# A decoder layer on eight cores: mixer products and attention's out-projection later in the order, w_in in single blocks, first loads staggered, softmax normalisation on ScalarE

## The diff under test

Orders: a mixer tile's products come 3 us later in nominal time and its pooling product 2.8 us later, attention's out-projection 5.2 us later, the transposes of the mixer's keys 0.8 us later. Banks: the keys' transposes move from bank 5 to 3, and the first six tiles' transposes of probabilities from bank 5 to 4. Weights: `w_in` is stored and loaded in 22 blocks of 512 KB per half into four buffers, where it was 11 blocks of 1 MB in two. First loads: x tiles 4 to 7 are issued after tile 2 has landed, and the second to fourth block of `w_in` behind them; ScalarE executes one small Silu at the start; VectorE takes two of the first four copies of transposed x. Attention: the softmax normalisation is four activations on ScalarE (one a head, with the reciprocal as scale), where it was one VectorE multiplication, and the cast of the third layer norm's rows moves from ScalarE to GpSimd.

```diff
         return M0 + WIN + TILE * (g - 16) + 21.0 + 1.8 * nh
-    return t_a(g - 32) + 14.8 + 1.8 * nh
+    return t_a(g - 32) + 20.0 + 1.8 * nh
 def t_res(g, nh):
...
         ("g", 2, 53.0), ("v", 2, 54.9), ("v", 3, 56.8), ("g", 3, 58.7)]
-T_KT = (36.2, 39.2)
+T_KT = (37.0, 40.0)
...
         for hp in range(2):
-            plan.append((t_w(u) + T_KT[hp], 5, ("kT", u, hp)))
+            plan.append((t_w(u) + T_KT[hp], 3, ("kT", u, hp)))
     for i in range(NT):
...
         plan.append((b + 4.6, 3, ("pm", 2 * i + 1)))
-        plan.append((b + 2.0, 4, ("o", i)))
-        plan.append((b + 3.0, 2, ("pool", i)))
+        plan.append((b + 5.0, 4, ("o", i)))
+        plan.append((b + 5.8, 2, ("pool", i)))
         plan.append((b + 17.0, 5, ("on", i)))
...
             plan.append((t_a(i) + 1.75 * hp, hp, ("as", i, hp)))
-        plan.append((t_a(i) + 12.0, 5 if i < 6 else 4, ("et", i)))
+        plan.append((t_a(i) + 12.0, 4, ("et", i)))
     count = [0] * 8
...
     mem_d = din("mem", [NMEM, D])
-    wf_in_d = [din("wf1_in", [11, 128, KC * 512]), din("wf2_in", [11, 128, KC * 512])]
+    wf_in_d = [din("wf1_in", [JC, 128, KC * 256]), din("wf2_in", [JC, 128, KC * 256])]
     wf_out_d = [din("wf1_out", [128, JC * D]), din("wf2_out", [128, JC * D])]
...
         mhalf = A.f32(4)
+        warm = A.f32(4)
         cols = A.f32(NCOLS)
...
         A = Alloc(P_WI, P_S)
-        wi = [A.bf16(KC, 512), A.bf16(KC, 512)]
+        wi = [A.bf16(KC, 256) for _ in range(4)]
         sg = [A.f32(TG), A.f32(TG)]
...
             if 32 <= g < 48:
-                e.wait_ge(sem("ln_nb_act"), g - 31)
+                e.wait_ge(sem("ln_nb_pool"), g - 31)
             elif g < 48:
...
                     e.tensor_copy(nb[n % 2], z).then_inc(sem("ln_nb"), 1)
-        def ln_nb_act(e):
+        def ln_nb_pool(e):
             for n, g in enumerate(SEQ):
...
                     nb_free(e, n)
-                    e.activation(nb[n % 2], zt[n % 4], AF.Identity).then_inc(sem("ln_nb_act"), 1)
+                    e.tensor_copy(nb[n % 2], zt[n % 4]).then_inc(sem("ln_nb_pool"), 1)
         def ln_tr_pe(e):
...
         def x_load_pool(e):
             for tt in range(4, NT):
-                yield -98.0 + tt if tt < 8 else t_x(tt) - 25.0
+                yield -98.0 + tt + 0.25 if tt < 8 else t_x(tt) - 25.0
+                if tt == 4:
+
+                    e.wait_ge(sem("z_load2"), 16)
                 if tt >= 8:
...
         def x_xt_act(e):
             for tt in range(NT):
+                if tt in (0, 2):
+                    continue
                 yield t_x(tt) + 1.0
...
                 e.activation(XT[:, :, tt * 128:(tt + 1) * 128], bank_bf16(key, KC), AF.Identity).then_inc(free(key), 1)
+        def x_xt_dve(e):
+            for tt in (0, 2):
+                yield t_x(tt) + 1.0
+                key = ("x", tt)
+                e.wait_ge(full(key), after(key))
+                e.tensor_copy(XT[:, :, tt * 128:(tt + 1) * 128], bank_bf16(key, KC)).then_inc(free(key), 1)
+
         def ffn_a_pe(e, f):
...
                     j, tg = step(s)
-                    ld = half * 11 + s // 4
-                    w = wi[ld % 2]
-                    c0 = (j % 2) * 128
+                    ld = half * JC + j
+                    w = wi[ld % 4]
                     t0 = half * 1024 + tg * TG
...
                                 xt_done(e, 32 + t)
-                    e.wait_ge(sem(f"f{f}_wi{ld % 2}"), 16 * (ld // 2 + 1))
+                    e.wait_ge(sem(f"f{f}_wi{ld % 4}"), 16 * (ld // 4 + 1))
                     key = ("gate", f, half, s)
                     bank_free(e, key)
-                    mm_chain(e, ps(key), [(w[:, k, c0:c0 + 128], XT[:, k, tok]) for k in range(KC)]).then_inc(full(key), 1)
+                    mm_chain(e, ps(key), [(w[:, k, 0:128], XT[:, k, tok]) for k in range(KC)]).then_inc(full(key), 1)
                     yield t_ffn(f, half, s) + 1.73
...
                     bank_free(e, key)
-                    mm_chain(e, ps(key), [(w[:, k, 256 + c0:256 + c0 + 128], XT[:, k, tok]) for k in range(KC)]).then_inc(
+                    mm_chain(e, ps(key), [(w[:, k, 128:256], XT[:, k, tok]) for k in range(KC)]).then_inc(
                         full(key), 1)
         def ffn_silu_act(e, f):
...
         def ffn_wi_pool(e, f):
-            for ld in range(22):
-                half, jj = ld // 11, ld % 11
-                if ld < 2:
-                    yield F_AT[f] + ((-112.0, -101.0) if f == 0 else (-60.0, -59.0))[ld]
+            for ld in range(2 * JC):
+                if ld < 4:
+                    yield F_AT[f] + ((-112.0, -97.0, -93.5, -91.5) if f == 0 else (-60.0, -59.0, -58.0, -57.0))[ld]
                     if f == 1:
...
                 else:
-                    ph, pj = (ld - 2) // 11, (ld - 2) % 11
-                    yield t_ffn(f, ph, 4 * pj + 3) + 3.5
-                    key = ("up", f, ph, 4 * pj + 3)
+
+                    ph, pj = (ld - 4) // JC, (ld - 4) % JC
+                    s1 = 4 * (pj // 2) + 2 + pj % 2
+                    yield t_ffn(f, ph, s1) + 3.5
+                    key = ("up", f, ph, s1)
                     e.wait_ge(full(key), after(key))
-                e.dma_start(out=wi[ld % 2].rearrange("p k n -> p (k n)").rearrange("p (r e) -> p r e", e=2048),
-                            in_=wf_in_d[f][jj].rearrange("p (r e) -> p r e", e=2048)).then_inc(sem(f"f{f}_wi{ld % 2}"), 16)
+                e.dma_start(out=wi[ld % 4].rearrange("p k n -> p (k n)"), in_=wf_in_d[f][ld % JC]).then_inc(
+                    sem(f"f{f}_wi{ld % 4}"), 16)
         def ffn_wo_pool(e, f):
...
             e.tensor_copy(identB, identF).then_inc(sem("ident"), 1)
-            e.memset(mhalf, -0.5)
+            e.memset(mhalf, -0.5).then_inc(sem("mhalf"), 1)
             e.memset(scanmask, 1.0).then_inc(sem("konst"), 1)
...
         def const_act(e):
+            yield -99.0
+            e.wait_ge(sem("mhalf"), 1)
+            e.activation(warm, mhalf, AF.Silu)
             yield F_AT[0] + 20.0
...
                 o = ps(key)
-                yield t_tile(i) + 2.0
+                yield t_tile(i) + 5.0
                 e.wait_ge(free(("sc", i)), after(("sc", i)))
...
                 for c in range(2):
-                    yield t_tile(i) + (2.3, 7.8)[c]
+                    yield t_tile(i) + (5.2, 8.2)[c]
                     kc = 2 * i + c
...
         def mix_osq_act(e):
             for i in range(NT):
-                yield t_tile(i) + 8.6
+                yield t_tile(i) + 9.0
                 key = ("o", i)
...
         def mix_pool_pe(e):
             for i in range(NT):
-                yield t_tile(i) + 3.0
+                yield t_tile(i) + 5.8
                 key = ("pool", i)
...
         def mix_pool_act(e):
             for i in range(NT):
-                yield t_tile(i) + 3.8
+                yield t_tile(i) + 6.6
                 key = ("pool", i)
...
                         ins.then_inc(free(key), 1)
-        def att_norm_dve(e):
+        def att_rec_dve(e):
             for i in range(NT):
...
                 e.reciprocal(a[:, 12:16], a[:, 8:12]).then_inc(sem("a_rec"), 1)
-                yield t_a(i) + 7.1
-                e.wait_ge(sem("a_rec"), i + 1)
-                e.tensor_tensor(E16[i % 2], E16[i % 2], a[:, 12:16].unsqueeze(2).to_broadcast([128, 4, NMEM]), ALU.mult).then_inc(
-                    sem("a_nrm"), 1)
+
+        def att_norm_act(e):
+            for i in range(NT):
+                a = astat[i % 2]
+                for h in range(4):
+                    yield t_a(i) + 7.4 + 0.6 * h
+                    e.wait_ge(sem("a_rec"), i + 1)
+                    ins = e.activation(E16[i % 2][:, h, :], E16[i % 2][:, h, :], AF.Identity, scale=a[:, 12 + h:13 + h])
+                ins.then_inc(sem("a_nrm"), 1)
         def att_et_pe(e):
...
         def _(e):
-            weave(ln_load_act(e), const_act(e), x_xt_act(e), ln_nb_act(e), ffn_silu_act(e, 0), ln_xt_act(e), prep_act(e),
+            weave(ln_load_act(e), const_act(e), x_xt_act(e), ffn_silu_act(e, 0), ln_xt_act(e), prep_act(e),
                   mix_proj_act(e), mix_log_act(e), mix_exp_act(e), mix_kt_act(e), mix_osq_act(e), mix_on_act(e), mix_pool_act(e),
-                  att_exp_act(e), att_et_act(e), ffn_silu_act(e, 1))
+                  att_exp_act(e), att_norm_act(e), att_et_act(e), ffn_silu_act(e, 1))
         @block.vector
         def _(e):
-            weave(const_dve(e), x_cast_dve(e), ffn_h_dve(e, 0), ln_res_dve(e), ln_mom_dve(e), ln_norm_dve(e),
+            weave(const_dve(e), x_cast_dve(e), x_xt_dve(e), ffn_h_dve(e, 0), ln_res_dve(e), ln_mom_dve(e), ln_norm_dve(e),
                   mix_cum_dve(e), mix_kd_dve(e), mix_qd_dve(e), mix_mask_dve(e), mix_state_dve(e), mix_on_dve(e),
-                  att_max_dve(e), att_norm_dve(e), ffn_h_dve(e, 1))
+                  att_max_dve(e), att_rec_dve(e), ffn_h_dve(e, 1))
         @block.gpsimd
         def _(e):
```

(9 more changed lines are left out.)

## What the kernel has to compute

```python
def _swiglu(h, w_in, w_out):
    gate, up = jnp.split(h @ w_in, 2, axis=-1)
    return (jax.nn.silu(gate) * up) @ w_out

def _parallel_mixer(h, w_in, lb, gnorm, pool_w, pool_scale, w_out):
    q, f, i, g, v = jnp.split(h @ w_in, [512, 1024, 1536, 2048], axis=-1)
    q = jax.nn.silu(q);  forget = lb + (1.0 - lb) * jax.nn.sigmoid(f)
    # per head of 128, in chunks of 64 tokens:
    #   o = (decayed causal scores) @ i + (q * exp(cum)) @ state
    #   state = exp(last) * state + (k * exp(last - cum))^T @ i,  k = 1 - forget
    o = _hgrn2_chunk_scan(heads(q), heads(1.0 - forget), heads(i), heads(jnp.log(forget)))
    o = o * lax.rsqrt(jnp.mean(jnp.square(o), -1, keepdims=True) + RMS_EPS) * gnorm * jax.nn.silu(g)
    p = _causal_multiscale_pool(v, pool_w, pool_scale)   # trailing means over 2, 4, 8, 16 tokens
    return jnp.concatenate([o, p], axis=-1) @ w_out

def _memory_attention(h, mem, wq, wk, wv, wo):           # 4 heads of 256, 256 memory tokens
    s = jnp.einsum('bshd,bmhd->bhsm', h @ wq, mem @ wk) * (256 ** -0.5)
    p = jax.nn.softmax(s, axis=-1)
    return jnp.einsum('bhsm,bmhd->bshd', p, mem @ wv) @ wo

# x is (8, 2048, 1024) float32, D_FF = 2816, ALPHA = 2 ** 0.25
h = _layernorm(ALPHA * h + 0.5 * _swiglu(h, w_ffn1_in, w_ffn1_out), ln1_g, ln1_b)
h = _layernorm(ALPHA * h + _parallel_mixer(h, ...), ln2_g, ln2_b)
h = _layernorm(ALPHA * h + _memory_attention(h, mem, ...), ln3_g, ln3_b)
h = _layernorm(ALPHA * h + 0.5 * _swiglu(h, w_ffn2_in, w_ffn2_out), ln4_g, ln4_b)
```

## Baseline

| what | value |
|---|---|
| time | 1482.81 us |
| the profiled execution | 1484.59 us, span of its slowest core (core 3) 1483.0 us |
| spans of the eight cores | 1466.6 to 1483.0 us |
| busy: TensorE / VectorE / ScalarE / GpSimd | 1368.1 / 641.8 / 396.6 / 180.0 us |
| share of the 16 DMA engines' span: weights' queue / other queue | 30.9% / 16.2% |
| L374, matmul chains | 6016 matmuls, 1301.0 us busy |
| L1321, softmax normalisation, VectorE | 16 times, mean 1226 ns, 19.6 us busy |
| L512, cast of the normalised rows, ScalarE | 16 times, mean 1057 ns, 16.9 us busy |
| L1339, evacuation of the transposed probabilities, ScalarE | 16 times, mean 1020 ns |

### Profiler output for the unedited kernel

One profiled execution on the slowest core, in us unless ns is written; L12 is line 12 of the kernel. 1 busy time (PEld: TensorE's weight loads), 2 busy tenths in 40 slices (PEclk: granted clock), 3 DMA queues, 4 the chain that ended last, 5 costly groups with the idle time before them and its releaser, 6 DMA issues.

```text
span 1483.0 us, 22099 instructions; the slowest of 8 cores (1466.6 to 1483.0 us)
## 1 busy us (share of the span) xinstructions
PE 1368.1 (92%) x7184; PEld 655.3 (44%) x7184; DVE 641.8 (43%) x913; ACT 396.6 (27%) x766; POOL 180.0 (12%) x341
## 2 busy tenths in 40 slices
PE   4989999999999989899998788779999999999997
PEld 2434444554444444444444333334444444444443
DVE  1311144411113552768676778686122254212255
ACT  2112211232221135645544244344211000111100
POOL 1321100100000011323222220110000000000000
PEclk9999999999999999999999899999999999999999
DMA  7699774456758434021216336953544332443121
GB/s 142 100 175 143 125 155 119 107 107 124 139 127 163 141 88 113 29 73 60 69 55 183 120 105 153 209 145 111 108 81 86 61 111 114 86 82 65 26 101 70
DMA packets 37533, 162.00 MB, mean 109 GB/s; under 512 B 3888, under 2 KB 7984, under 8 KB 28464
## 3 DMA queue, kind: packets, MB, share of 16 engines
q0 software_dynamic: 11664, 77.08, 30.9%
q1 hardware_dynamic: 25472, 82.46, 16.2%
q10 hardware_dynamic: 288, 1.05, 0.3%
HBM read 198.25 MB, written 39.39 MB: 160 GB/s over the span
## 4 chain that ended last, share of the span: by engine, by line
PE 82%; DMA 7%; issue 3%; ACT 3%; DVE 3%; POOL 1%; SPq 0%; DVEq 0%; ACTq 0%; POOLq 0%
PE ps L374 78%; DMA arena<-resid 3%; PE ps L382 2%; DMA arena<-wf_in 1%; DMA arena<-x 1%; DMA resid<-arena 1%; DVE arena L495 1%; ACT arena L532 1%; ACT arena L1339 1%; DVE arena L499 1%; PE ps L1159 1%; ACT arena L976 0%; DVE arena L1284 0%; PE ps L1103 0%; ACT arena L1173 0%
## 5 line engine op out<-in xcount | busy, mean ns | idle before, releaser
L374 PE MATMUL ps<-arena 128*128 128x512 bf16 (+2 forms) x6016 | 1301.0, 376 | 47.7 <-ACT arena L1339 26.3
L374 PEld LDWEIGHTS ps<-arena 128*128 128x128 bf16 x6016 | 579.0, 99 | 716.1 <-issue 83.7
L624 DVE SCALAR_TENSOR_TENSOR arena<-arena,ps 128x512 bf16<-128x512 f32 x176 | 120.9, 687 | 502.7 <-PE ps L374 502.6
L610 ACT ACTIVATE arena<-ps 128x512 f32<-128x512 f32 x176 | 105.0, 596 | 470.0 <-PE ps L374 470.0
L451 DVE SCALAR_TENSOR_TENSOR arena<-arena,ps 128x512 f32<-128x512 f32 x128 | 87.6, 684 | 150.4 <-PE ps L374 136.5
L495 DVE SCALAR_TENSOR_TENSOR arena<-arena 128x1024 f32<-128x1024 f32 x64 | 82.2, 1284 | 52.1 <-POOL arena L484 52.1
L382 PE MATMUL ps<-arena 128*128 128x128 bf16 x784 | 64.6, 228 | 38.5 <-DVE arena L551 18.8
L469 DVE BATCH_NORM_STATS2 arena<-arena 128x6 f32<-128x512 f32 x128 | 88.5, 692 | 13.6 <-DVE arena L451 13.2
L653 POOL DMA_DIRECT2D arena<-wf_in x44 | 24.1, 547 | 538.7 <-PE ps L374 512.6
L499 DVE SCALAR_TENSOR_TENSOR arena<-arena 128x1024 f32<-128x1024 f32 x64 | 81.9, 1280 | 4.4 <-DVE arena L495 4.4
L382 PEld LDWEIGHTS ps<-arena 128*128 128x128 bf16 x784 | 54.2, 102 | 58.3 <-issue 42.5
(11 more groups left out here) (95 smaller groups left out, 482.8 us busy)
## 6 DMA issues: line engine op xcount, KB each, us to landing
arena<-wf_in POOLq DMA_DIRECT2D x44, 1024.0 KB, 10.4
resid<-arena SPq DMA_DIRECT2D x48, 512.0 KB, 3.5
arena<-resid SPq DMA_DIRECT2D x48, 512.0 KB, 5.0
arena<-wf_out POOLq DMA_DIRECT2D x6, 1536.0 KB, 18.0
out<-arena SPq DMA_DIRECT2D x16, 512.0 KB, 2.7
arena<-x SPq DMA_DIRECT2D x14, 512.0 KB, 4.8
arena<-lngb SPq DMA_DIRECT2D x8, 512.0 KB, 14.6
arena<-wmi POOLq DMA_DIRECT2D x4, 1024.0 KB, 22.2
```

The source lines that it names most:

```text
L374: ins = e.matmul(out, l, r, start=(i == 0), stop=(i == n - 1))
L610: e.activation(sg[n % 2], ps(key), AF.Silu).then_inc(free(key), 1)
L624: e.scalar_tensor_tensor(H[:, j, tg * TG:(tg + 1) * TG], sg[n % 2], 0.5, ps(uk), ALU.mult, ALU.mult).then_inc(free(uk), 1)
```

## Timing with the edit

Slower: a run takes 0.61% more time than it did.

The change made the kernel slightly slower: 1491.91 us against 1482.58 us for the kernel before, each the median of ten runs. The ratio is 1.0061, 95% interval [1.0048, 1.0074], so 9 us were lost. Four of the ten executions of each kernel, slower by 5 to 16% with cores of one die at a lower granted clock, are left out of the ratio. The profiled execution of the kernel after has spans of 1477.8 to 1489.6 us, the slowest being core 4's; the granted clock of its cores is 0.974 to 0.977, where it was 0.978 to 0.983.

What follows compares the result with a forecast made beforehand. TensorE, busy 1368 of 1483 us, was taken to bound the kernel. Terms of 15 + 18 + 8 + 4 + 3 + 5 - 10 = 43 us off 1482.8 gave 1440 us, 8 times in 10 between 1415 and 1468.

Steps and rivals of the forecast that it cites:

- The masked scores' product: 15 us to be taken back: Mixer: three more microseconds of other work go ahead of the products that wait 17.8 us for masked scores; 15 us won.
- 18 us for the out-projection: Attention: out-projection, waiting 26.3 us for the transposed probabilities' evacuation, moves 5.2 us later; 18 us won.
- 8 for the bank: Transposes wait 18.4 us for the layer norm's evacuation of their PSUM bank; moving some to other banks wins 8 us.
- 10 for the price: Attention: four more ScalarE activations a tile, a longer chain to the transposes and a slower GpSimd cast; 10 us lost.
- w_in and the start: 4 and 3 us: Four smaller buffers remove the 5.4 us wait for w_in, winning 4; at the kernel's start, x landing earlier wins 3.
- the first term: Weight loads: the one 5.4 us wait for w_in should go with four smaller buffers; 4 us won.
- The clock: 5 us to come back: Between 820 and 960 us, lower granted clock costs about 12 us extra; fewer gaps perhaps return half, 5 us.
- The way to the other side: Mixer and attention: later products delay state recurrence and third layer norm, each tile losing about 1 us net; 1486 us.

## Afterwards

### Why the prediction was wrong

The prediction was 1440 us, faster by 43, with a range from 1415 to 1468. The kernel took 1491.91 us, slower by 9, with a ratio of 1.0061 [1.0048, 1.0074].

**The main cause** is one constant. In the mixer, the product of the second chunk's queries with the state (the second-chunk product) moved from +7.8 to +8.2 in nominal time. The list of the changes, which says that a tile's products come 3 us later, holds for the masked scores' and the first-chunk product and not for this one. The nominal time is only a place in TensorE's queue, and between those two places stand the second half of the out-projection in fifteen of the sixteen tiles and a projection of the next unit in nine: 24 chains of 8 matmuls, 1.73 us each, 41.5 us. With that number alone put back, the changed kernel took 1451.05 us, a ratio of 0.9797 [0.9781, 0.9814]; that is 39 us, and inside the predicted range. With that number alone changed in the old kernel, its ratio was 1.0283 [1.0166, 1.0399]; on its four cores with a granted clock of 0.97 the mixer's stage, from the first tile's scores to the last's, took 297.2 to 298.6 us instead of 263.2 to 268.2, about 32 us more. The product starts a chain that four engines share: squares on ScalarE, root and gate on GpSimd, gated output on VectorE, and behind it in VectorE's queue the layer norm, the mask and the state addition that the next tile's products on TensorE need. In the changed kernel one turn of it took 19.3 us between the second-chunk products of the seventh and the eighth tile, against 17.3 in the old one and 16.1 with the constant put back. VectorE stood 50.4 us waiting for GpSimd's gate where it had stood 11.8, and TensorE stood 34.4 us before the state's update product of a tile's second chunk, for which VectorE's state addition has to free the bank. The stage grew from 267.4 to 294.3 us.

**The masked scores' product: 15 us to be taken back.** This is the step that failed. The wait of 17.8 us before that product did vanish, but all the mixer's moves together cost 33 us: with all of them put back the changed kernel took 1457.73 us, a ratio of 0.9841 [0.9822, 0.986] against 1.0061. The prediction took the mixer's moves as some 3 us of other work put in front of the waiting product, and asked only which wait they remove. It did not ask what starts behind the moved products. The move that mattered was the smallest, 0.4 us, and the prediction did not mention it. The other moves of the mixer helped, by less than half of the 15: with the second-chunk product back at its old place, keeping the rest later won 0.0044, about 6.5 us (an estimated 3 to 10 by the intervals), against putting the whole order back (0.9797 against 0.9841). The old order has 20.8 us of waiting for the masked scores; the new one has none there, but 17.9 us before the state's update product, which now stands ahead of them.

**Attention: 18 us for the out-projection and 8 for the bank, less 10 for the price.** The net of 16 us was about right. With attention's part alone the old kernel became 14 us faster, a ratio of 0.9906 [0.9889, 0.9923]; in the changed kernel the time from the last tile's scores to the end fell by 14.2 us. TensorE's 26.3 us before the out-projection are gone, and 10.8 us before the next scores are new, for banks that ScalarE's exponentials free; that is the size of the price. The four activations took 497 ns each, 27.6 us in all, where 30 were reckoned from the exponentials' 472 ns, and the cast took 1091 ns on GpSimd against 1057 on ScalarE.

**w_in and the start: 4 and 3 us.** The sum agrees in size with what could be measured, but the wait for w_in did not go as the first term has it. The old kernel with attention's part took 0.9906 and the changed kernel with the mixer's old order took 0.9841; they differ by the w_in blocks, the first loads and the bank of the keys' transposes, 9.6 us together, give or take 4 by the intervals. TensorE's waits for w_in still add up to 5.4 us, now in four pieces: one of them, 2.5 us, is at the start, at 30 us, where the second block was indeed queued behind x. The single old wait of 5.4 us, at 104 us, is down to 2.9 us in three. The three parts were not run apart, so what each is worth stays open.

**The clock: 5 us to come back.** Between 860 and 960 us the granted clock did rise from 0.91 to 0.95. Between 820 and 860 us it stayed at 0.83. Reckoned as the prediction did, 28.6 and 83.9 us of matmuls at these clocks cost an estimated 9 us extra instead of 12, so 3 us came back and not 5; with the second-chunk product at its old place the two stretches had 0.87 and 1.00. The clock was lower in the mixer: between 640 and 820 us it was 0.92 where it had been 0.97, and 0.94 with the constant put back. In the old kernel with the late product alone it was 0.91 on the four cores whose mean was 0.97. The two levels are 1.2 and 2.4 GHz, so 0.92 means, by an estimate, some 16% of the stretch at the lower one; TensorE had waits of up to 5.4 us in it. The clock's share in the 39 us stays open.

**The way to the other side** was half named. It had the later products push the state recurrence and the later out-projections push the third layer norm, each tile giving back about 1 us more than it wins, and came to 1486 us. The state addition was indeed late, and TensorE's longest new wait is for it. But what made it late was the chain over the squares and the gate: VectorE waited 7.8 us for the state's copy and 50.4 us for the gate. The part after the mixer got faster by 14.2 us, and the mixer lost 1.7 us a tile, although its other moves helped.

**What stays open.** That the constant makes the loss is shown by two runs with that one number changed, in the new kernel and in the old. The chain that comes back to TensorE's queue (the ring) is read from the waits, and not shown by a run that cuts it. Which link would have to be cut is not settled. With GpSimd's gate and VectorE's gated output moved behind the layer norm, the time did not change (1.0054 [1.0038, 1.007]): TensorE's two waits went from 53.4 to 48.6 us in sum and changed owner. With the transposes of the gated output moved later as well, it was 1.0025 [1.0005, 1.0046]. So the place of the gated output in VectorE's queue is not what costs the 39 us, and of the moves tried only the earlier product gave the time back.

### What to carry to other kernels

In a kernel whose queues are merged by nominal times, a constant is a rank, not a delay. Before moving an instruction by 0.4 us, list what stands between its old and its new place, count it over all tiles, and follow what the moved instruction starts. When a consumer is moved later to hide a wait, look at whether it is itself the producer of a chain over other engines that comes back to the same queue; an engine's own waits ahead of an instruction tell nothing about that. A bundle of moves that ends at no gain deserves one run for each constant: here one number hid 2.6%. A wait that vanishes from the list can come back under another name: sum an engine's waits over the stage before counting one as won.

### What the runs showed of the hardware

GpSimd's small power of 128x4 elements took 1040 ns on average in the changed kernel. It took 1659 ns on average where GpSimd's root and gate had been moved beside VectorE's two layer-norm passes. With the transposes of the gated output moved later as well, it took 2.13 us in one tile, whose second pass, L500, ran on VectorE from 723.82:

```profile
723.82 1.28 DVE L500 SCALAR_TENSOR_TENSOR arena<-arena 128x1024 f32<-128x1024 f32 x1 [0.18 <-DVE arena L496]
...
723.88 2.13 POOL L1202 TENSOR_TENSOR arena<-arena 128x4 f32<-128x4 f32 x1
```

VectorE pays too. With the transposes in their place, one of its products of 128x512, 0.75 us on average in the changed kernel, took 1.56 us when it started beside the gate on GpSimd:

```profile
707.19 1.56 DVE L1045 SCALAR_TENSOR_TENSOR arena<-arena 128x512 bf16<-128x512 f32 x1
...
707.16 1.04 POOL L1207 TENSOR_TENSOR arena<-arena 128x512 f32<-128x512 f32 x1 [0.20 <-POOL arena L1202]
```

The order of those two queues is therefore a cost of its own. How much of it reached the time of those two kernels is not shown. The Trainium skill, in "SBUF — State Buffer", section "Who interferes with whom", says that a VectorE instruction with two inputs in SBUF contends with a GpSimd instruction that reads SBUF, and that whichever comes second waits for the whole of the other. Both passes have two SBUF inputs, and the trace agrees with a contention of these two: the 1.04 us grew by 1.09 us where it began 0.06 us after the start of a pass of 1.28.
